# The last layer's end-of-pass meeting moved to the head of the next round, in a two-layer hybrid decoder on one core

## The chip, the core and the metric

The kernel runs on one core of one Trainium2 chip, as one program in which five engines run their own instruction streams: TensorE (PE in the profile), VectorE (DVE), ScalarE (ACT), GpSimd (POOL) and SyncE (SP). The metric is the device time of one execution in microseconds (us); the time before is the median of three runs. A profiled execution is a run of its own, and its span reaches from its first to its last recorded instruction.

## What is computed

Two layers over 512 tokens of width 1024, in fp32. Each adds the output of three groups of heads to `x`, and then a mixture of experts in which each token goes to two of sixteen gated experts:

```python
for l in range(DEPTH):                       # DEPTH = 2
    h = rms_norm(x, norm1_g[l])
    ...                                      # retention, block-sparse and memory heads
    x = x + jnp.concatenate([y_ret, y_moba, y_mem], axis=-1) @ w_out[l]
    x = x + hier_moe(rms_norm(x, norm2_g[l]), ...)

# hier_moe: the best group of 4, then the best 2 of its 4 experts
for e in range(N_EXPERTS):                   # 16
    hid = jax.nn.silu(t @ w_gate[e]) * (t @ w_up[e])
    out = out + combine[:, e:e + 1] * (hid @ w_down[e])
```

## The kernel before

Matrix products are taken in three parts, each operand being split into a high and a low part. SP loads weights in units of 512 KB, ACT makes a unit's high part (`expert_hi`), DVE its low part (`expert_lo`), and PE multiplies.

The experts of a layer run in **passes**. One pass gives each expert a table of 128 slots and runs the experts in turn: POOL gathers an expert's tokens from DRAM (`gather_dma`) into `xg`, PE, ACT and DVE turn them and apply the expert, ACT writes the result to `ysb` (`results`), and POOL scatters it to the DRAM tensor `pair_rows` (`scatter`). If some expert has more than 128 tokens, further passes, here called rounds, run in the same loop (`Fori(0, rounds)`, up to four); the number of rounds is read at the end of the first pass (`rounds_of`). In this run there is one pass in each layer (POOL scatters 31 times: 16 in the first layer and 15 in the last, whose last expert is added straight from PSUM). What only a second round needs stands at the loop's head under `If(r > 0)`, and the other branch is nearly empty.

The order on each engine is the order of the code, and semaphores tie the engines together. At the end of every pass four things stand that serve the next one:

- the **slot table of the next round**: DVE subtracts 128 from every position and marks the slots (L1560 and `mark_slots`, L1401); PE turns the marks into a table in PSUM by eight matmuls (`slot_table`, L1964); DVE reads it into token and pair numbers (`read_slots`, L1407 to L1414);
- the **meeting**: PE, ACT and DVE each add one to `s_arrive` (`arrive`, L459) and wait for `s_go` (`depart`, L462, at L2080, L1032 and L1590); POOL waits for the three arrivals (L737), clears the range of semaphores of a pass (L739) and adds one to `s_go` (L741);
- the **memory rows**: POOL loads `mem` (1 MB) into `mem_rows` (`load_memory`, L582, shown as `proj<-in_mem`), which the next layer's attention reads;
- the loop's own count and branch (DVE L1458, PE L1972, ACT L933, POOL L668).

In the last layer the end of the pass also makes the result. POOL reads `pair_rows` back in eight transfers of 512 KB (L730) into `early`; DVE adds each to `x` (`add_pairs`, L1536); ACT and DVE split the last expert's result (`own_hi` L1029, `own_lo` L1571); PE puts its rows on their tokens (`direct`, L2064 and L2065), and DVE adds these (`add_last`, L1547). SP stores each quarter of `x` as soon as it is done (L575), and waits for the four stores. L70 is the program's end, where every engine has an instruction named DRAIN and all then wait for one another; L2131 is the same at the start. L370 is `apart`, a marker that follows a wait.

Of the kernel before, what the change touches and what calls it, by code (L numbers as in the profile page):

```python
# [22 lines left out]
NT = SEQ // 128  # L23
# [41 lines left out]
def build(nc, a, out):  # L65
# [4 lines left out]
    with ctx:  # L70
# [297 lines left out]
        def apart(eng):  # L368

            eng.sem_inc(s_apart, 1)  # L370
# [90 lines left out]
        def depart(eng, p):  # L461
            eng.wait_ge(s_go, p + 1)  # L462


        @block.sync
        def _(sp):
# [113 lines left out]
        def _(pool):  # L580
            def load_memory():
                pool.dma_start(mem_rows, a["mem"][0].rearrange("(t p) d -> p t d", p=128)).then_inc(s_memx, 16)  # L582
# [19 lines left out]
            for layer in range(DEPTH):  # L602
# [65 lines left out]
                with pool.Fori(0, rounds) as r:  # L668
                    p = pool.snap(passes, min_val=0, max_val=NT * DEPTH)
                    stored = [former + r * 128, former + r * (112 if layer == DEPTH - 1 else 128)]  # L670

                    def gather(i, col):

                        pool.tensor_copy(tok_now[:, i, :], slot_tok[:, bass.ds(col, 1)]).then_inc(s_last, 1)

                    def gather_dma(i, rows):
                        pool.indirect_dma_start(
                            out=xg[:, i, :], out_offset=None, in_=h2_d,
                            in_offset=bass.IndirectOffsetOnAxis(ap=rows, axis=0),
                            bounds_check=SEQ - 1, oob_is_err=False).then_inc(s_xg[i], 16)  # L680

                    def landed(i, count):
                        pool.wait_ge(s_yst[i], count)
                        pool.sem_inc(s_yfree, 1)

                    def scatter(i, e2, col):

                        pool.tensor_copy(pair_now[:, i, :], slot_pair[:, bass.ds(col, 1)]).then_inc(s_pair, 1)
                        pool.wait_ge(s_pair, e2 + (i + 1))
                        apart(pool)  # L690
                        pool.wait_ge(s_ye, e2 + (i + 2))
                        apart(pool)
                        pool.indirect_dma_start(  # L693
                            out=y_d, out_offset=bass.IndirectOffsetOnAxis(ap=pair_now[:, i, :], axis=0),
                            in_=ysb[:, i, :], in_offset=None,
                            bounds_check=2 * SEQ - 1, oob_is_err=False).then_inc(s_yst[i], 16)

                    pool.sem_inc(s_yfree, 1)
                    pool.wait_ge(s_memx, p * 16 + 16)
                    apart(pool)  # L700
                    with pool.If(r > 0):
                        gather_dma(0, slot_tok[:, 0:1])
                    with pool.Else():
                        pool.dma_start(spare[:, :], a["const_pack"][0:16, 0:2]).then_inc(s_xg[0], 16)
                    gather_dma(1, slot_tok[:, 1:2])
                    pool.wait_ge(s_rounds, layer + 1)
                    apart(pool)
                    pool.reg_mov(rounds, rounds_of(pool))
                    with pool.Fori(0, E_N // 2 - 1) as pair:
                        e2 = pool.snap(pair * 2)  # L710
                        for i in range(2):
                            pool.wait_ge(s_xgt, e2 + (i + 1))
                            apart(pool)
                            gather(i, pair * 2 + (i + 2))
                            pool.wait_ge(s_last, e2 + (i + 1))
                            apart(pool)
                            gather_dma(i, tok_now[:, i, :])
                            landed(1 - i, stored[1 - i] + (pair * 16 + 16))
                            scatter(i, e2, pair * 2 + i)
                    if layer < DEPTH - 1:  # L720
                        landed(1, stored[1] + 8 * E_N)
                    scatter(0, E_N - 2, E_N - 2)
                    if layer == DEPTH - 1:
                        pool.wait_ge(s_yst[1], stored[1] + 8 * E_N)
                        apart(pool)
                        pool.wait_ge(s_yst[0], stored[0] + 8 * E_N)
                        apart(pool)
                        for q in LAST_ORDER:
                            r0 = SEQ * (q % 2) + 128 * (q // 2)
                            pool.dma_start(early[:, q, :], y_d[r0:r0 + 128, :]).then_inc(s_yg[q], 16)  # L730
                    pool.wait_ge(s_xgt, E_N)
                    load_memory()
                    if layer < DEPTH - 1:
                        pool.wait_ge(s_yst[0], stored[0] + 8 * E_N)
                        apart(pool)
                        scatter(1, E_N - 2, E_N - 1)
                    pool.wait_ge(s_arrive, p * 3 + 3)  # L737
                    apart(pool)
                    pool.sem_clear(range(s_first.num, s_last.num + 1))  # L739
                    pool.sem_inc(s_go, 1)  # L740
                    pool.reg_add(passes, passes, 1)  # L741


# [1 line left out]
        def _(sc):  # L745
# [15 lines left out]
            for layer in range(DEPTH):  # L761
# [171 lines left out]
                with sc.Fori(0, rounds) as r:  # L933
                    p2 = sc.snap(passes, min_val=0, max_val=NT * DEPTH)
                    base_p = sc.snap(layer * U_ATT + U_ATT + p2 * U_PASS), ring(), False
                    sc.sem_inc(s_ye, 1)
                    with sc.If(r > 0):
                        for n in range(NW):
                            expert_hi(sc, base_p, n)
                    with sc.Else():  # L940
                        sc.nop()

                    def rows_hi(i, count):
                        sc.wait_ge(s_xgt, count)
# [74 lines left out]
                    if layer < DEPTH - 1:  # L1019
                        results(E_N, 0, end[0], U_FIRST + U_E + FT)  # L1020
                        sc.wait_ge(s_ye, E_N + 1)
                        arrive(sc)
                    else:
                        sc.wait_ge(s_ye, E_N)
                        arrive(sc)
                        sc.wait_ge(s_used, end[0] + (U_FIRST + U_E + FT + NW))
                        apart(sc)
                        for q in range(2):
                            sc.activation(own_hi[:, 512 * q:512 * q + 512], bank[2 + q][:, :], ACT.Copy)\  # L1029
                                .then_inc(s_own_hi, 1)  # L1030
                    depart(sc, p2)
                    sc.reg_add(loaded, loaded, (U_PASS - NS) * per_unit)  # L1032
                    sc.reg_add(passes, passes, 1)

# [2 lines left out]
        def _(dv):  # L1037
# [27 lines left out]
            for layer in range(DEPTH):  # L1065
# [388 lines left out]
                chain(dv.tensor_tensor(wtok[:, 0, :], td[:, :], gw[:, :], ALU.mult))  # L1454
                chain(dv.tensor_tensor(wtok[:, 1, :], wtok[:, 0, :], te[:, :], ALU.mult))

                dv.reg_mov(rounds, 1)
                with dv.Fori(0, rounds) as r:  # L1458
                    p2 = dv.snap(passes, min_val=0, max_val=NT * DEPTH)
                    base_p = dv.snap(layer * U_ATT + U_ATT + p2 * U_PASS)  # L1460
                    with dv.If(r > 0):
                        for n in range(NW):
                            expert_lo(dv, base_p, n)
                        first_rows_lo()
# [92 lines left out]
                    hidden_lo(E_N)  # L1557
                    dv.reg_mov(rounds, rounds_of(dv))

                    dv.tensor_scalar(pos[:, :, :], pos[:, :, :], -128.0, None, ALU.add).then_inc(s_tail, 1)  # L1560
                    dv.wait_ge(s_tail, 1)
                    for q in range(2):
                        mark_slots(q, s_tail_at)
                    if layer == DEPTH - 1:
                        for k in range(4):
                            add_pairs(k)
                        for q in range(2):
# [13 lines left out]
                    dv.wait_ge(s_tail_tab, 1)  # L1581
                    read_slots(bank[5][:, 0:E_N * VALS], s_tail, s_tail, 1,
                               (s_pair, E_N - 1 if layer == DEPTH - 1 else E_N))
                    dv.wait_ge(s_tail, 5)
                    dv.wait_ge(s_htl, E_N)
                    if layer < DEPTH - 1:
                        dv.sem_inc(s_xd, NT)
                    arrive(dv)
                    depart(dv, p2)
                    dv.reg_add(passes, passes, 1)  # L1590


# [1 line left out]
        def _(pe):  # L1594
# [50 lines left out]
            for layer in range(DEPTH):  # L1645
# [326 lines left out]
                with pe.Fori(0, rounds) as r:  # L1972
# [49 lines left out]
                        gate_up(i, base_e, n0 + 9, 5, 3)  # L2022

                    with pe.If(r > 0):
                        pe.wait_ge(s_xd, p2 * NT + NT)
                        apart(pe)
                        pe.wait_ge(s_xg[0], p2 * 128 + 16)
# [28 lines left out]
                    slot_table(bank[5][:, 0:E_N * VALS], s_tail_at, 1, s_tail_tab)  # L2056
                    pe.wait_ge(s_used, end + (U_FIRST + U_E + FT + NW))
                    arrive(pe)

                    def direct(t, half):  # L2060

# [5 lines left out]
                    if layer == DEPTH - 1:  # L2067
# [11 lines left out]
                    depart(pe, p2)  # L2079
                    pe.reg_add(passes, passes, 1)  # L2080


# [59 lines left out]
```

## Time and profile before

| what | us |
|---|---|
| median of three runs (lowest, highest) | 1144.54 (1143.12, 1145.28) |
| profiled execution: its own time | 1147.08 |
| profiled execution: its span | 1145.3 |
| PE, DVE, ACT, POOL busy in the span | 1094.8, 897.8, 732.3, 183.5 |

The profiled execution's own time is 1.8 us longer than its span, and 2.5 us above the median of the runs. Busy time is an average over stages: what is said of one stage is read from that stage's rows. Times in rows are counted from the span's start.

### The profile page before, as it was taken

What the parts mean: (1) busy time and instruction counts of PE and PEld (TensorE: products, weight loads), DVE (VectorE), ACT (ScalarE), POOL (GpSimd) and SP (SyncE); (2) the same over time, 40 slices, a digit from 0 to 9 for tenths busy, and PEclk for the clock granted to TensorE, in tenths of its full rate; (3) what the DMA queues carried; (4) which work ended last, traced back from release to release, by engine and by line L of the source; (5) the groups of instructions that cost most, each with busy time, mean ns of one, the idle gap of its engine ahead of it and who ended that gap; (6) DMA issues with size and microseconds to landing.
All of it is one profiled execution on the core that took longest, in us unless ns stands there. A gap on an engine that the chain in (4) does not pass through costs nothing.

```text
span 1145.3 us, 18345 instructions
## 1 busy us (share of the span) xinstructions
PE 1094.8 (96%) x5639; PEld 916.5 (80%) x5639; DVE 897.8 (78%) x1355; ACT 732.3 (64%) x1044; POOL 183.5 (16%) x232
## 2 busy tenths in 40 slices
PE   7999999999999999999879999999999999999994
PEld 6887888888888888888668878888878888888873
DVE  5468776658999999999574787673789999999986
ACT  5735433425898888888554454441378898888870
POOL 1100402001121221221210005100012121121201
PEclk9999999999999999999989999999899999999997
DMA  9522111219999979999773121212499996999976
GB/s 358 168 74 74 56 56 65 92 38 346 371 375 390 361 265 382 386 393 384 261 249 111 54 94 48 74 32 98 152 343 376 377 376 264 356 384 391 381 286 257
DMA packets 121218, 274.81 MB, mean 240 GB/s; under 512 B 13164, under 2 KB 13404, under 8 KB 121024
## 3 DMA queue, kind: packets, MB, share of 16 engines
q1 hardware_dynamic: 106976, 240.25, 56.8%
q0 software_dynamic: 14176, 33.79, 7.9%
q8 instruction: 29, 0.48, 0.2%
q14 instruction: 37, 0.30, 0.1%
HBM read 267.41 MB, written 22.54 MB: 253 GB/s over the span
## 4 chain that ended last, share of the span: by engine, by line
PE 78%; DVE 12%; DMA 4%; issue 2%; ACT 1%; POOL 1%; POOLq 0%; DVEq 0%; SPq 0%; ACTq 0%
PE bank L1605 21%; PE bank L1607 21%; PE bank L1606 21%; PE bank L1637 2%; DVE w_lo L447 2%; PE bank L1979 2%; PE bank L1833 1%; PE bank L1998 1%; PE bank L1773 1%; PE bank L1767 1%; DMA proj<-pair_rows 1%; PE bank L1879 1%; DMA xg<-h_scratch,slot_tok 1%; PE bank L1929 1%; DVE proj L1120 1%
## 5 line engine op out<-in xcount | busy, mean ns | idle before, releaser
L441 DVE TENSOR_TENSOR w_lo<-stage,w_hi 128x1024 fp32r<-128x1024 f32 x244 | 293.5, 1220 | 8.9 <-ACT w_hi L436 1.5
L436 ACT ACTIVATE w_hi<-stage 128x1024 fp32r<-128x1024 f32 x236 | 246.4, 1059 | 42.4 <-PE bank L1607 42.4
L1605 PE MATMUL bank<-w_hi,hT_hi 128*128 128x512 f32 x384 | 156.4, 407 | 2.3 <-DVE mq_both L1147 1.3
L1607 PE MATMUL bank<-w_hi,hT_lo 128*128 128x512 f32 x384 | 150.3, 391 | 0.0
L1606 PE MATMUL bank<-w_lo,hT_hi 128*128 128x512 f32 x384 | 149.6, 390 | 0.0
L441 DVE TENSOR_TENSOR more_lo<-stage,more_hi 128x1024 fp32r<-128x1024 f32 x124 | 146.0, 1218 | 2.4 <-ACT more_hi L436 1.4
L436 ACT ACTIVATE more_hi<-stage 128x1024 fp32r<-128x1024 f32 x124 | 127.7, 1061 | 14.0 <-PE bank L1607 14.0
L1605 PE MATMUL bank<-w_hi,xgT_hi 128*128 128x512 f32 x264 | 103.3, 391 | 1.1 <-DVE xgT_lo L1439 1.1
L1607 PE MATMUL bank<-w_hi,xgT_lo 128*128 128x512 f32 x264 | 102.8, 390 | 0.0
L1606 PE MATMUL bank<-w_lo,xgT_hi 128*128 128x512 f32 x264 | 102.7, 389 | 0.0
L1605 PE MATMUL bank<-more_hi,xgT_hi 128*128 128x512 f32 x248 | 101.9, 411 | 0.0
L447 DVE SCALAR_TENSOR_TENSOR w_lo<-stage,g_cols,w_hi 128x512 fp32r<-128x512 f32 x96 | 70.5, 782 | 39.7 <-ACT w_hi L401 38.8
L401 ACT ACTIVATE w_hi<-stage,g_cols 128x512 fp32r<-128x512 f32 x96 | 63.5, 719 | 55.1 <-PE bank L1607 52.4
L1605 PE MATMUL bank<-w_hi,hidT_hi 128*128 128x512 f32 x248 | 97.3, 393 | 0.3
L1607 PE MATMUL bank<-more_hi,xgT_lo 128*128 128x512 f32 x248 | 97.2, 392 | 0.0
L1606 PE MATMUL bank<-more_lo,xgT_hi 128*128 128x512 f32 x248 | 96.8, 390 | 0.0
L1607 PE MATMUL bank<-w_hi,hidT_lo 128*128 128x512 f32 x248 | 96.6, 389 | 0.0
L1606 PE MATMUL bank<-w_lo,hidT_hi 128*128 128x512 f32 x248 | 96.5, 389 | 0.0
L693 POOL DMA_INDIRECT pair_rows<-ysb,pair_now x31 | 31.6, 1020 | 345.4 <-PE bank L1979 164.7
L1605 PEld LDWEIGHTS bank<-w_hi,hT_hi 128*128 128x128 f32 x384 | 72.3, 188 | 16.9 <-issue 2.9
L1607 PEld LDWEIGHTS bank<-w_hi,hT_lo 128*128 128x128 f32 x384 | 72.1, 188 | 15.8
L1606 PEld LDWEIGHTS bank<-w_lo,hT_hi 128*128 128x128 f32 x384 | 72.4, 189 | 12.7
(285 smaller groups left out, 2053.4 us busy)
## 6 DMA issues: line engine op xcount, KB each, us to landing
stage<-in_w_exp_up SPq DMA_DIRECT2D x124, 512.0 KB, 6.2
stage<-in_w_exp_gate SPq DMA_DIRECT2D x122, 512.0 KB, 6.2
stage<-in_w_exp_down SPq DMA_DIRECT2D x122, 512.0 KB, 6.0
stage<-in_w_in SPq DMA_DIRECT2D x40, 512.0 KB, 6.1
stage<-in_w_out SPq DMA_DIRECT2D x16, 512.0 KB, 3.7
stage<-in_w_mem_kv SPq DMA_DIRECT2D x8, 512.0 KB, 7.3
h_scratch<-act POOLq DMA_DIRECT2D x8, 512.0 KB, 2.9
early<-pair_rows POOLq DMA_DIRECT2D x8, 512.0 KB, 7.2
```

The costliest lines, as they stand in the source:

```text
L401: ins = eng.activation(w_hi[:, n % NW, part_], stage[:, n % NS, part_], ACT.Copy, scale=gain)
L436: eng.activation(x_hi[n % NX], src, ACT.Copy).then_inc(s_hi, 1)
L441: eng.tensor_tensor(x_lo[n % NX], src, x_hi[n % NX].bitcast(f32), ALU.subtract).then_inc(s_lo, 1)
L447: ins = eng.scalar_tensor_tensor(out=w_lo[:, n % NW, part_], in0=stage[:, n % NS, part_], scalar=gain, in1=w_hi[:, n % NW, part_].bitcast( ...
L693: pool.indirect_dma_start(out=y_d, out_offset=bass.IndirectOffsetOnAxis(ap=pair_now[:, i, :], axis=0), in_=ysb[:, i, :], in_offset=None, b ...
L1120: chain(dv.tensor_tensor(v3, v3, bc(rstdq[:, col:col + H].unsqueeze(2), [128, H, DH]), ALU.mult))
L1605: pe.matmul(dst, l_hi, r_hi, start=start, stop=False)
L1606: pe.matmul(dst, l_hi, r_lo, start=False, stop=False)
L1607: return pe.matmul(dst, l_lo, r_hi, start=False, stop=stop)
L1637: ins = pe.transpose(bank[b][:, 128 * q:128 * q + 128], src(q), ident)
L1767: ins = pe.matmul(o[:, 256 + 64 * h:320 + 64 * h], probsT[:, j % 2, 256 * g + 128 * k:256 * g + 128 * k + 128], cv[:, k, 64 * h:64 * h + 6 ...
L1979: ins = pe.transpose(bank[4 + k // 4][:, 128 * (k % 4):128 * (k % 4) + 128], xg[:, i, 128 * k:128 * k + 128], ident)
```

## The change

In the last layer (`layer == DEPTH - 1`) alone, the marks, the table, its reading and the meeting leave the end of the pass. They now stand at the loop's head under `If(r > 0)`, on DVE, PE, ACT and POOL, so that they run only if there is another round. POOL's `load_memory()` and its wait for `s_xgt` are left out of the last layer, and so is its wait for `s_memx` at the head. In both layers two increments at the loop's head move behind the `If`: POOL's of `s_yfree` and ACT's of `s_ye`.

```diff
+        def meet(eng, passes):
+            arrive(eng)
+            eng.wait_ge(s_go, eng.snap(passes, min_val=1, max_val=NT * DEPTH))
+            apart(eng)
...
-                    pool.sem_inc(s_yfree, 1)
-                    pool.wait_ge(s_memx, p * 16 + 16)
-                    apart(pool)
+                    if layer < DEPTH - 1:
+                        pool.wait_ge(s_memx, p * 16 + 16)
+                        apart(pool)
                     with pool.If(r > 0):
+                        if layer == DEPTH - 1:
+                            pool.wait_ge(s_arrive, pool.snap(passes, min_val=1, max_val=NT * DEPTH) * 3)
+                            apart(pool)
+                            clear()
                         gather_dma(0, slot_tok[:, 0:1])
...
+                    pool.sem_inc(s_yfree, 1)
                     gather_dma(1, slot_tok[:, 1:2])
...
-                    pool.wait_ge(s_xgt, E_N)
-                    load_memory()
                     if layer < DEPTH - 1:
+                        pool.wait_ge(s_xgt, E_N)
+                        load_memory()
                         pool.wait_ge(s_yst[0], stored[0] + 8 * E_N)
                         apart(pool)
                         scatter(1, E_N - 2, E_N - 1)
-                    pool.wait_ge(s_arrive, p * 3 + 3)
-                    apart(pool)
-                    pool.sem_clear(range(s_first.num, s_last.num + 1))
-                    pool.sem_inc(s_go, 1)
+                        pool.wait_ge(s_arrive, p * 3 + 3)
+                        apart(pool)
+                        clear()
...
                     with dv.If(r > 0):
+                        if layer == DEPTH - 1:
+                            mark_tail()
+                            read_tail(bank[5], E_N - 1)
+                            meet(dv, passes)
...
                     with pe.If(r > 0):
+                        if layer == DEPTH - 1:
+                            slot_table(bank[5][:, 0:E_N * VALS], s_tail_at, 1, s_tail_tab)
+                            meet(pe, passes)
```

`mark_tail` and `read_tail` are the old lines under a name, and `clear` is the clearing with its increment of `s_go`; ACT's `meet` stands likewise at its `If`.

POOL's last rows before, from the last scatter to the program's end:

```order
L693 DMA pair_rows<-ysb,pair_now 1024x1024 [waits s_pair,s_ye]
L724 ISA
L726 ISA [waits s_yst1]
L730 DMA early<-pair_rows 128x1024 [waits s_yst0]
L730 DMA early<-pair_rows 128x1024 x7
L582 DMA proj<-in_mem 128x2x1024 [waits s_xgt]
L737 ISA
L739 ISA [waits s_arrive]
L741 ISA
L668 COMPARE_AND_BRANCH
L70 UNCONDITIONAL_BRANCH
```

And now, with the line numbers of the changed kernel (its L744 is the old L730):

```order
L698 DMA pair_rows<-ysb,pair_now 1024x1024 [waits s_pair,s_ye]
L738 ISA
L740 ISA [waits s_yst1]
L744 DMA early<-pair_rows 128x1024 [waits s_yst0]
L744 DMA early<-pair_rows 128x1024 x7
L754 ISA
L673 COMPARE_AND_BRANCH
L70 UNCONDITIONAL_BRANCH
```

Between the eight reads and the program's end POOL has neither the load of the memory rows nor the wait for the three arrivals.

DVE's last rows before, from the adds of the last token tile:

```order
L1547 SCALAR_TENSOR_TENSOR x<-bank,prod,x 128x512 [waits s_direct]
L1547 SCALAR_TENSOR_TENSOR x<-bank,prod,x 128x512
L1407 TENSOR_REDUCE slot_n<-bank 128x16 [waits s_tail_tab]
L1408 TENSOR_REDUCE slot_n<-bank 128x16
L1412 TENSOR_SCALAR slot_tok<-slot_n 128x16 [waits s_tail,s_pair]
L1414 TENSOR_SCALAR slot_pair<-slot_n 128x16 [waits s_tail]
L462 REGISTER_ALU [waits s_tail,s_htl]
L1590 ISA [waits s_go]
L1458 COMPARE_AND_BRANCH
L70 UNCONDITIONAL_BRANCH
```

And now:

```order
L1572 REGISTER_ALU
L1574 REGISTER_ALU [waits s_sum]
L1578 SCALAR_TENSOR_TENSOR x<-bank,prod,x 128x512 [waits s_direct]
L1578 SCALAR_TENSOR_TENSOR x<-bank,prod,x 128x512
L1615 ISA
L1485 COMPARE_AND_BRANCH
L70 UNCONDITIONAL_BRANCH
```

The table's reading and the wait for `s_go` are gone from behind the last add, so that DVE goes from the add to the program's end. The marks are likewise gone from ahead of DVE's first `add_pairs`.

POOL's rows at the head of the last layer's loop before:

```order
L668 UNCONDITIONAL_BRANCH [waits s_h2st,s_slot]
L668 ISA
L699 ISA
L701 COMPARE_AND_BRANCH [waits s_memx]
L677 DMA xg<-h_scratch,slot_tok 128x1024
L701 UNCONDITIONAL_BRANCH
L704 DMA spare<-in_const_pack 16x2
L703 UNCONDITIONAL_BRANCH
L677 DMA xg<-h_scratch,slot_tok 128x1024
```

And now:

```order
L673 UNCONDITIONAL_BRANCH [waits s_h2st,s_slot]
L710 COMPARE_AND_BRANCH
L712 ISA
L704 ISA [waits s_arrive]
L682 DMA xg<-h_scratch,slot_tok 128x1024
L710 UNCONDITIONAL_BRANCH
L717 DMA spare<-in_const_pack 16x2
L716 UNCONDITIONAL_BRANCH
L682 DMA xg<-h_scratch,slot_tok 128x1024
```

The clearing stands in the branch for a further round, and the first round's branch jumps over two more rows.

## Rows read from the trace of the kernel before

**Rows 1.** The page: share of the chain that ended last, by engine.

```profile
PE 78%; DVE 12%; DMA 4%; issue 2%; ACT 1%; POOL 1%; POOLq 0%; DVEq 0%; SPq 0%; ACTq 0%
```

**Rows 2.** The chain that ended last, its end: start us, us, what.

```profile
1119.21 7.63 DMA early<-pair_rows
...
1138.79 0.08 DVE slot_pair L1414
```

**Rows 3.** SyncE's waits, 1128 to 1147 us: total us, times, longest us.

```profile
SPq L70 <- PEq L70: 4.0, 1, 4.0
SPq L70 <- DMA out_x<-x: 2.3, 1, 2.3
```

**Rows 4.** Line L70, the program's end: ns min/median/max, first to last start in us.

```profile
L70 POOLq EVENT_SEMAPHORE  x2: 17/17/17, 1145.1 to 1145.2; - x2
...
L70 POOLq DRAIN  x1: 5303/5303/5303, 1139.8 to 1139.8; - x1
L70 DVEq DRAIN  x1: 17/17/17, 1139.8 to 1139.8; - x1
...
L70 SPq DRAIN  x1: 13/13/13, 1141.3 to 1141.3; - x1
```

**Rows 5.** Line L2131, the program's start, same columns.

```profile
L2131 POOLq DRAIN  x1: 183/183/183, 0.3 to 0.3; - x1
```

**Rows 6.** Timeline of DVE, 1116 to 1140 us: start, us, instruction [idle before].

```profile
1119.27 0.17 DVE L1560 TENSOR_SCALAR pos<-pos 128x8 f32<-128x8 f32 x1
1119.48 1.29 DVE L1401 TENSOR_TENSOR probs<-slots,pos 128x512 bf16<-128x512 f32 x2
1120.81 2.53 DVE L1536 SCALAR_TENSOR_TENSOR x<-early,prod,x 128x1024 f32<-128x1024 f32 x2
1124.47 2.49 DVE L1536 SCALAR_TENSOR_TENSOR x<-early,prod,x 128x1024 f32<-128x1024 f32 x2 [1.13 <-DMA early<-pair_rows]
1126.88 1.28 DVE L1571 TENSOR_TENSOR own_lo<-bank,own_hi 128x512 fp32r<-128x512 f32 x2
...
1135.67 2.72 DVE L1547 SCALAR_TENSOR_TENSOR x<-bank,prod,x 128x512 f32<-128x512 f32 x4
```

**Rows 7.** Timeline of POOL, 1090 to 1146 us, its last two rows.

```profile
1117.07 4.27 POOL L730 DMA_DIRECT2D early<-pair_rows  x8 [2.81 <-DMA pair_rows<-ysb,pair_now]
1121.29 0.77 POOL L582 DMA_DIRECT2D proj<-in_mem  x1
```

**Rows 8.** Line L730, the eight reads: landing times in us.

```profile
L730 POOL DMA_DIRECT2D early<-pair_rows x8: 557/566/573, 1117.1 to 1120.8; - x8
...
DMA to landing us min/median/max: 3.6/7.2/9.8
```

**Rows 9.** Line L575, the four stores: landing times in us.

```profile
L575 SPq DMA_DIRECT2D out_x<-x x4: 332/335/351, 1132.1 to 1138.5; - x4
...
DMA to landing us min/median/max: 2.6/2.6/2.6
```

**Rows 10.** Stretches: us, busy of PE, PEld, DVE, ACT, POOL, granted clock, DMA share, GB/s.

```profile
1119.20:1124.90 5.70, 5.60 (x26) 4.47 (x27) 4.43 (x6) 0.00 (x0) 2.86 (x6) 1.00 0.98 372
1124.90:1128.80 3.90, 1.46 (x14) 1.18 (x14) 3.90 (x5) 1.09 (x2) 0.00 (x0) 1.00 1.02 414
1128.90:1132.20 3.30, 3.30 (x9) 2.03 (x8) 3.21 (x5) 0.00 (x0) 0.00 (x0) 0.50 0.88 361
```

**Rows 11.** Timeline of PE, 1124.8 to 1134 us.

```profile
1124.86 0.41 PE L1964 MATMUL bank<-marks,probs 128*128 128x64 bf16 x8
1127.71 0.47 PE L2064 MATMUL bank<-own_hi,tok_at 128*128 128x512 f32 x1 [2.44 <-DVE own_lo L1571]
```

**Rows 12.** The waits of 840 to 850 us, at the head of the last layer's pass.

```profile
PE bank L1979 <- DMA xg<-h_scratch,slot_tok: 0.9, 1, 0.9
```

**Rows 13.** Line L701, POOL's branch at the loop's head.

```profile
L701 POOLq COMPARE_BRANCH  x2: 55/56/58, 273.4 to 836.6; - x2
```

**Rows 14.** Tile early, all instructions: landing times in us, the shortest first.

```profile
DMA to landing us min/median/max: 1.6/7.1/12.5
```

More of the change, by code:

```diff
@@ L696, in scatter, with clear @@
                             bounds_check=2 * SEQ - 1, oob_is_err=False).then_inc(s_yst[i], 16)
-                    pool.sem_inc(s_yfree, 1)
-                    pool.wait_ge(s_memx, p * 16 + 16)
-                    apart(pool)
+                    def clear():
+                        pool.sem_clear(range(s_first.num, s_last.num + 1))
+                        pool.sem_inc(s_go, 1)
+                    if layer < DEPTH - 1:
+                        pool.wait_ge(s_memx, p * 16 + 16)
+                        apart(pool)
                     with pool.If(r > 0):
+                        if layer == DEPTH - 1:
+                            pool.wait_ge(s_arrive, pool.snap(passes, min_val=1, max_val=NT * DEPTH) * 3)
+                            apart(pool)
+                            clear()
                         gather_dma(0, slot_tok[:, 0:1])
@@ L935, in _ @@
                     base_p = sc.snap(layer * U_ATT + U_ATT + p2 * U_PASS), ring(), False
-                    sc.sem_inc(s_ye, 1)
                     with sc.If(r > 0):
+                        if layer == DEPTH - 1:
+                            meet(sc, passes)
                         for n in range(NW):
@@ L941, in _ @@
                         sc.nop()
+                    sc.sem_inc(s_ye, 1)
                     def rows_hi(i, count):
@@ L1024, in _ @@
                         sc.wait_ge(s_ye, E_N)
-                        arrive(sc)
                         sc.wait_ge(s_used, end[0] + (U_FIRST + U_E + FT + NW))
@@ L1030, in _ @@
                                 .then_inc(s_own_hi, 1)
-                    depart(sc, p2)
+                    if layer < DEPTH - 1:
+                        depart(sc, p2)
                     sc.reg_add(loaded, loaded, (U_PASS - NS) * per_unit)
@@ L1455, in _, with mark_tail, read_tail @@
                 chain(dv.tensor_tensor(wtok[:, 1, :], wtok[:, 0, :], te[:, :], ALU.mult))
+                def mark_tail():
+                    dv.tensor_scalar(pos[:, :, :], pos[:, :, :], -128.0, None, ALU.add).then_inc(s_tail, 1)
+                    dv.wait_ge(s_tail, 1)
+                    for q in range(2):
+                        mark_slots(q, s_tail_at)
+                def read_tail(b, copied):
+                    dv.wait_ge(s_tail_tab, 1)
+                    read_slots(b[:, 0:E_N * VALS], s_tail, s_tail, 1, (s_pair, copied))
+                    dv.wait_ge(s_tail, 5)
+                    dv.wait_ge(s_htl, E_N)
                 dv.reg_mov(rounds, 1)
@@ L1558, in _ @@
                     dv.reg_mov(rounds, rounds_of(dv))
[L1560 to L1564, printed above, removed]
+                    if layer < DEPTH - 1:
+                        mark_tail()
+                    else:
                         for k in range(4):
@@ L1580, in _ @@
                         add_last(3)
[L1581 to L1585, printed above, removed]
                     if layer < DEPTH - 1:
+                        read_tail(bank[5], E_N)
                         dv.sem_inc(s_xd, NT)
-                    arrive(dv)
-                    depart(dv, p2)
+                        arrive(dv)
+                        depart(dv, p2)
                     dv.reg_add(passes, passes, 1)
@@ L2024, in _ @@
                     with pe.If(r > 0):
+                        if layer == DEPTH - 1:
+                            slot_table(bank[5][:, 0:E_N * VALS], s_tail_at, 1, s_tail_tab)
+                            meet(pe, passes)
                         pe.wait_ge(s_xd, p2 * NT + NT)
@@ L2055, in _ @@
                     pe.reg_mov(rounds, rounds_of(pe))
-                    slot_table(bank[5][:, 0:E_N * VALS], s_tail_at, 1, s_tail_tab)
-                    pe.wait_ge(s_used, end + (U_FIRST + U_E + FT + NW))
-                    arrive(pe)
+                    if layer < DEPTH - 1:
+                        slot_table(bank[5][:, 0:E_N * VALS], s_tail_at, 1, s_tail_tab)
+                        pe.wait_ge(s_used, end + (U_FIRST + U_E + FT + NW))
+                        arrive(pe)
                     def direct(t, half):
@@ L2078, in _ @@
                         direct(3, 1).then_inc(s_direct, 1)
-                    depart(pe, p2)
+                    if layer < DEPTH - 1:
+                        depart(pe, p2)
                     pe.reg_add(passes, passes, 1)
```

## The prediction

> **What bounds the kernel now.** I read five views, from the whole span to its end. The page first: PE holds 78% of the chain that ended last [rows 1], and its work in the expert passes isn't touched. So the change can pay only where PE is no longer the bound, which is the last 25 us, or at the head of the last layer's pass, where a branch is lengthened.
>
> The chain's end comes second. Behind the eight reads it goes through DVE, and it stops at DVE's last reading of the slot table, at 1138.87 (1138.79 + 0.08) [rows 2]. The span is 1145.3. So 6.4 us lie behind the last piece of work that this view can follow, and a reader who stops here misses them.
>
> SyncE's waits and the rows of the program's end fill that gap, and they are the ones to look at longest. SP waits 2.3 us for its stores and then 4.0 us more for "PEq L70" [rows 3]. That name is a trap: L70 is where all engines meet. The rows of L70 say who is late. DVE's DRAIN begins at 1139.8 and takes 17 ns, SP's begins at 1141.3 and takes 13 ns, and POOL's begins at 1139.8 and takes 5303 ns, to 1145.1; POOL's two closing semaphore rows come right behind it, at 1145.1 and 1145.2 [rows 4]. So POOL ends the program, 3.8 us after SP had nothing left to do.
>
> Why does POOL come to its DRAIN only at 1139.8? Its last transfer was issued at 1122.06 (1121.29 + 0.77) [rows 7]. From then on it stood in the wait for three arrivals. DVE's arrival is the last, since it reads the slot table after its last add, which ends at 1138.39 (1135.67 + 2.72) [rows 6]; the reading ends at 1138.87, and clearing and departing take the rest to 1139.8.
>
> **The change, part by part.**
>
> *The meeting leaves POOL's tail: -3.8 us.* In the new order POOL goes from the eight reads straight to the program's end. Their issue ends at 1121.34 (1117.07 + 4.27) [rows 7], so DRAIN begins at about 1121.4. If it costs 5.3 us from its start, it ends at 1126.7. If it first waits for POOL's own transfers, the last of which lands at 1130.6 (1120.8 + 9.8) [rows 8], and then takes its 5.3 us, it ends at 1135.9. Both are before SP is ready, with 5.4 us to spare in the worse case. SP's end is not touched by the meeting: its last store is issued at 1138.5 and lands 2.6 us later [rows 9], and its DRAIN is at 1141.3. What follows POOL's DRAIN now (1145.1 to the span's end, 0.2 us) will follow SP's: 1141.3 + 0.2 = 1141.5. Against 1145.3 that is -3.8. DVE is no rival for being last: with its last add at 1138.39 it arrives 2.9 us before SP.
>
> *DVE's marks ahead of the adds: 0, bounds 0 and -0.1.* They take from 1119.27 to 1120.77 (1.5 us) and the first add starts at 1120.81 [rows 6]. The cover is the first read's landing, 3.6 us after its issue at 1117.07, at 1120.7 [rows 7, 8]. Without the marks DVE waits there instead. If the rows were there already, it would be worth 1.5 us.
>
> *DVE's reading of the table: nothing further.* Its 0.5 us stand behind the last add, and SP's last store starts from that add. What the reading delayed was POOL, and that is in the first term.
>
> *PE's table: 0, bounds -0.1 and +1.0.* Eight matmuls, 0.41 us at 1124.86; then PE idles until 1127.71, for `own_lo` [rows 11]. The idle time grows by 0.4 us. The risk is in the clock. It was granted at 1.00 (2.4 GHz) from 1124.9 to 1128.8, where PE was busy for 1.46 of 3.9 us, and at 0.50 (1.2 GHz) from 1128.9 to 1132.2 [rows 10], in the middle of `direct`. If less work ahead of it brought the fall forward, the first matmuls of `direct`, which DVE's first `add_last` waits for, would be slower: some five of them by at most 0.2 us (the 0.47 of the first against about twice that at half the clock, less what overlaps), so +1.0. I take 0, since the matmuls that go are short.
>
> *The memory rows: 0, bounds 0 and -1.1.* 1 MB is issued behind the eight reads on the same queue [rows 7]. The DMA engines are at 0.98 to 1.02 busy meanwhile [rows 10], and DVE does wait for a read, 1.13 us ahead of its third add [rows 6]. If the load took bandwidth from the reads, taking it away gives those 1.13 us back, at most: from 1124.47 on DVE has no idle time that is named. But the eight reads hold 4.2 MB, which at 414 GB/s [rows 10] need 10.1 us; from about 1120 that is 1130, and the last lands at 1130.6. They fill the time by themselves, so I take 0. The stores do not meet the load either: all four land in 2.6 us [rows 9].
>
> *The head of the last layer's pass: 0, bounds -0.2 and +1.6.* POOL loses a wait and an increment ahead of its branch and makes the increment later. Each costs about 0.1 us. PE does wait here, 0.9 us for the rows of POOL's second gather [rows 12], so what POOL gains or loses is on the path one for one. The branch jumps farther. Before, it took 55 to 58 ns [rows 13]. If its target has to be fetched, that costs about a short transfer, of which the shortest in the trace took 1.6 us [rows 14].
>
> *The rest.* ACT's increment behind its `If` comes long before PE's first `down` needs it. ACT, PE and DVE lose their waits for `s_go`, with nothing queued behind but the end.
>
> **The sum**: 1147.08 - 3.8 = 1143.3 for a profiled execution. The runs' median is 2.5 us below the profiled time, so I carry the difference over: 1144.54 - 3.8 = **1140.7**.
>
> **Two rules weighed against this.** First the row: four engines' DRAINs cost nothing here and POOL's costs 5.3 us at the end [rows 4] and 0.18 us at the start [rows 5]. So its cost is not fixed, and the term rests on its being 5.3 us in runs that aren't profiled too.
> The Trainium skill, VectorE: DVE Perf Modes, section The DRAIN you can't avoid, has a DRAIN around the kernel as a constant of about 12 ns on all five engines. By that figure SP alone would end the program before as after, and the sum would be 1144.5. The rows of DVE and SP agree with it (17 and 13 ns), POOL's does not. That is rival 1 in its extreme.
>
> Second the row: POOL's branch of 55 to 58 ns shows no fetch [rows 13]. The Trainium skill, Runtime: NRT & Kernel Launch, section Instruction fetch mechanics, says that a taken branch to a target outside the two pages held has to wait until that page is fetched. This speaks against lengthening a branch's body, and it is rival 3; no run here has shown such a wait at this branch.
>
> **The rivals.**
>
> 1. *POOL's DRAIN is not what the timed runs wait for.* The profiled time is 2.5 us above the median; if all of that were DRAIN, it would last 2.8 us in a timed run, end at 1142.6, and gain 1.3: 1143.2. If its end hangs on the end of everything instead (it comes 4.0 us after the last store's landing at 1141.1), or if nothing of it is there without a profile, nothing changes: 1144.5. For it: a DRAIN of 0.18 us exists. Against it: POOL issues no store, and nothing in the rows ties the two.
> 2. *The reads land sooner.* The whole 1.1 us ahead of the third add: 1139.6. For it: the load is issued between the second and the third read's use. Against it: the reads' own bytes.
> 3. *The longer branch costs a fetch at the head.* +1.6: 1142.3.
> 4. *Slower: DRAIN holds up POOL's transfers.* POOL now enters DRAIN at 1121.4, with seven of its eight reads still to land. In the trace before, it only waited for semaphores while its transfers moved. If they stand still while DRAIN lasts, DVE's third add, and all behind it, comes 5.3 us later: +5.3 - 3.8 = +1.5, 1146.0. It decides from a pause of 3.8 us on, and beyond 6.1 us the change is slower by more than 0.2%. Against it: the DMA engines were busy while POOL did nothing.
>
> **How the numbers follow.** Likeliest 0.60, at 1140.0 to 1141.8 by the small bounds; rival 1 0.18 (half near 1143.2, half at 1144.5); rival 2 0.09; rival 3 0.07; rival 4 0.06. The range 1139.4 to 1143.4 holds the likeliest, rivals 2 and 3 and half of rival 1, 0.85 less what scatter takes. 0.2% is 2.3 us, about what this measurement can tell from no change (its three runs lie 2.2 us apart). Below 1142.25: the likeliest, rival 2 and half of rival 3, 0.73. Within: the other half, rival 1 and most of rival 4, 0.23. Above 1146.8: 0.04.
>
> **What would show it.** Right: POOL's DRAIN begins near 1121.4 of the old count and no longer ends last; SP's wait at L70 shrinks from 4.0 us to near 0; DVE's first add still waits for the first read; the span is about 1141.5. Wrong: DRAIN still ends some 4 us after the last store; DVE's third add moves; PE's wait for the second gather grows beyond 0.9 us; the span falls by 3.8 us but the median doesn't.

## The result

| | before | changed kernel |
|---|---|---|
| median of six runs each (us) | 1143.83 | 1139.72 |
| lowest, highest | 1141.09, 1145.28 | 1138.65, 1142.40 |
| ratio, 95% interval | | 0.9960 [0.9942, 0.9978] |
| a second comparison: median of 17 and of 5 runs | 1145.65 | 1140.56 |
| ratio, 95% interval | | 0.9953 [0.9940, 0.9966] |
| span of the profiled execution | 1145.3 | 1137.4 |
| from the issue of POOL's last scatter to the span's end | 32.0 | 27.9 |

The change makes the kernel 4.1 us faster in the first comparison and 5.1 us in the second. One of the ten runs of `touch` below took 1568.43 us and stays out of its ratio. The two profiles differ by more, 7.9 us, and only 4.1 of that lies in the tail. To see this, count from a row that both have. POOL's last scatter is issued at 1113.26 before and at 1109.45 now, so 3.8 us are gone before the tail begins.

Those 3.8 us are not the change's. `early_drain` below, in which nothing ahead of the tail differs from before, issues the same scatter at 1109.56. The next rows are two stretches between the passes, first of before, then of the changed kernel; the columns are those of [rows 10].

```profile
575.00:583.20 8.20, 5.87 (x19) 5.02 (x20) 6.22 (x8) 2.42 (x4) 2.56 (x8) 0.58 1.03 416
821.00:829.00 8.00, 7.54 (x38) 7.55 (x39) 5.33 (x25) 3.52 (x8) 0.53 (x1) 0.57 0.97 342
844.00:1113.00 269.00, 267.29 (x1261) 220.65 (x1262) 248.22 (x251) 232.61 (x273) 49.05 (x54) 1.00 0.95 359
```

```profile
575.00:583.20 8.20, 7.50 (x34) 6.53 (x35) 7.29 (x9) 3.99 (x7) 1.19 (x6) 0.79 1.05 402
821.00:829.00 8.00, 8.00 (x69) 7.99 (x69) 5.26 (x29) 1.80 (x4) 0.53 (x1) 0.79 0.94 348
840.00:1109.00 269.00, 267.11 (x1260) 220.47 (x1261) 248.53 (x251) 232.45 (x273) 51.81 (x54) 1.00 0.96 360
```

In the two short stretches, between the passes, TensorE was granted 0.58 and 0.57 on average before, and 0.79 in both now, and no code of these stretches was changed. POOL's scatters date the lead. It is 1.2 us at the first layer's first scatter (299.98 before, 298.81 now) and 1.1 at its last (562.14, 561.04), and 3.8 at the last layer's first (863.34, 859.55). So 2.7 of the 3.8 us arise between these last two, where the two stretches lie, and the rest ahead of the first pass. That the clock makes the 2.7 is likely, not shown, as no run sets it. The last layer's pass itself, the third row, holds the same work in the same time (1261 and 1260 matmuls in 269 us). The same scatter is issued at 1111.82 and 1109.84 in two more profiles of the changed kernel, so two profiles compare only from a common row on.

Now the tail. These are the changed kernel's rows at the program's end, columns as in [rows 4].

```profile
L70 POOLq EVENT_SEMAPHORE  x2: 17/17/17, 1137.2 to 1137.3; - x2
L70 POOLq DRAIN  x1: 12927/12927/12927, 1116.4 to 1116.4; - x1
L70 ACTq DRAIN  x1: 907/907/907, 1121.5 to 1121.5; - x1
L70 PEldq DRAIN  x1: 1197/1197/1197, 1128.4 to 1128.4; - x1
L70 DVEq DRAIN  x1: 2120/2120/2120, 1132.2 to 1132.2; - x1
...
L70 SPq DRAIN  x1: 13/13/13, 1137.2 to 1137.2; - x1
```

POOL's DRAIN is longer than before, 12.9 us against 5.3 [rows 4], and costs nothing. It begins at 1116.4 and ends at 1129.3, 7.9 us before SP's at 1137.2. A long row is no price; its end against the last engine's end is. SyncE's waits of the tail say the same, columns as in [rows 3]:

```profile
SPq L70 <- DMA out_x<-x: 2.3, 1, 2.3
SPq L70 <- PEq L70: 0.2, 1, 0.2
```

SP's wait for the others was 4.0 us and is 0.2. Its wait for its last store is the old 2.3, so SP now ends the program. DVE's timeline, columns as in [rows 6], shows that the adds were not helped:

```profile
1116.99 1.28 DVE L1567 SCALAR_TENSOR_TENSOR x<-early,prod,x 128x1024 f32<-128x1024 f32 x1 [1.63 <-DMA early<-pair_rows]
1118.87 1.28 DVE L1567 SCALAR_TENSOR_TENSOR x<-early,prod,x 128x1024 f32<-128x1024 f32 x1 [0.59 <-DMA early<-pair_rows]
1120.51 2.52 DVE L1567 SCALAR_TENSOR_TENSOR x<-early,prod,x 128x1024 f32<-128x1024 f32 x2 [0.36 <-DMA early<-pair_rows]
...
1131.57 2.72 DVE L1578 SCALAR_TENSOR_TENSOR x<-bank,prod,x 128x512 f32<-128x512 f32 x4
```

The marks are gone, and DVE spends their 1.5 us, and 0.1 more, waiting for the first read. It waits for the second and the third too. POOL's and the reads' own rows are as before, with the load of the memory rows gone:

```profile
1109.45 1.00 POOL L698 DMA_INDIRECT pair_rows<-ysb,pair_now  x1 [17.93 <-ACT ysb L980]
1113.27 4.26 POOL L744 DMA_DIRECT2D early<-pair_rows  x8 [2.82 <-DMA pair_rows<-ysb,pair_now]
```

```profile
DMA to landing us min/median/max: 3.6/7.1/9.7
```

### The profile page after: what moved, and what is told of

It reads as the page before. It is cut to its first block, busy times and chain, and to the rows that moved or that the text cites. A ratio compares the mean times of both kernels' runs of the same rounds, so it can differ in the third digit from the quotient of the medians.

```text
span 1137.4 us, 18310 instructions
## 1 busy us (share of the span) xinstructions
PE 1094.2 (96%) x5631; PEld 916.2 (81%) x5631; DVE 895.2 (79%) x1348; ACT 732.1 (64%) x1044; POOL 186.9 (16%) x231
## 4 chain that ended last, share of the span: by engine, by line
PE 79%; DVE 13%; DMA 3%; issue 3%; ACT 1%; POOL 0%; DVEq 0%; POOLq 0%; SPq 0%; ACTq 0%
PE bank L1630 21%; PE bank L1632 21%; PE bank L1631 21%; DVE w_lo L447 3%; PE bank L1662 3%; PE bank L2004 2%; PE bank L1858 2%; PE bank L2023 1%; PE bank L1798 1%; PE bank L1792 1%; DMA xg<-h_scratch,slot_tok 1%; PE bank L1954 1%; PE bank L1904 1%; DMA proj<-in_mem 1%; DVE proj L1135 1%
## 5 line engine op out<-in xcount | busy, mean ns | idle before, releaser
L1632 PEld LDWEIGHTS bank<-w_hi,hT_lo 128*128 128x128 f32 x384 | 72.1, 188 | 15.8
```

The lines of the kernel that those rows point to most:

```text
L1632: return pe.matmul(dst, l_lo, r_hi, start=False, stop=stop)
```

## The experiments

**The theories.** Theory A: the gain is the meeting alone. It kept POOL from its DRAIN until 1139.8, and a DRAIN entered that late holds the program up for 5.2 to 5.3 us. Theory B: the gain comes from the memory rows, whose load is out of the reads' way or out of DRAIN's. What is left open by A is what DRAIN's 5.3 us are.

Since the head of the tail moves from profile to profile, this table counts everything from the issue of POOL's last scatter. "Third read" is its landing, which DVE's third add waits for; the DRAINs of SP and POOL are the rows of L70, SP's by its start, which lasts 13 ns (all us).

| kernel | load | third read | SP's DRAIN | POOL's DRAIN: begins, lasts, ends |
|---|---|---|---|---|
| before | yes | 11.1 | 28.0 | 26.5, 5.3, 31.8 |
| touch | yes | 11.0 | 27.8 | 26.3, 5.3, 31.6 |
| no_load | no | 10.8 | 27.6 | 26.1, 5.2, 31.3 |
| no_load_2 | no | 11.6 | 28.7 | 27.2, 5.2, 32.5 |
| late_drain | no | 12.1 | 29.5 | 29.5, 5.2, 34.7 |
| changed kernel | no | 10.9 | 27.7 | 6.9, 12.9, 19.9 |
| after_again | no | 10.5 | 27.3 | 6.9, 12.7, 19.6 |
| after_third | no | 11.6 | 28.3 | 6.9, 13.5, 20.4 |
| table_kept | no | 10.4 | 27.2 | 6.9, 12.3, 19.3 |
| meeting_only | yes | 11.5 | 29.0 | 7.4, 15.7, 23.1 |
| load_back | yes | 11.0 | 27.9 | 7.4, 15.8, 23.2 |
| load_back_2 | yes | 11.2 | 28.0 | 7.4, 15.5, 22.9 |
| early_drain | yes | 11.4 | 28.8 | 27.2, 0.05, 27.3 |
| sp_reads | no | 10.4 | 27.1 | -0.1, 5.6, 5.6 |

**meeting_only**: the kernel before with the meeting alone moved to the head of a next round; table and load stay at the end. The two increments at the loop's head move with it.

```diff
-                    pool.wait_ge(s_arrive, p * 3 + 3)
+                    if layer < DEPTH - 1:
+                        pool.wait_ge(s_arrive, p * 3 + 3)
... (its clearing, and arrive and depart of DVE, ACT and PE likewise; under If(r > 0) as in the change)
```

> The kernel before with one part of the change alone: the last layer's meeting stands at the head of a next round; the slot table (marks, matmuls, reading) and the load of the memory rows stay at the end of the pass. The tail is counted from the issue of POOL's last scatter to the span's end: 32.0 us in the kernel before, 27.9 us in the changed one. Theory A (the whole gain is POOL's DRAIN leaving the program's end): tail 27.9 to 28.3, POOL's DRAIN begins about 9 us after that scatter and ends before SP's, ratio 0.996. Theory B (the load of the memory rows holds the end, by its traffic or by what DRAIN has to wait for): tail 30 or more, DRAIN ends last still.

Measured: 1141.20 us against 1145.69, ratio 0.9962 [0.9949, 0.9975]. Its interval overlaps both of the whole change's.

```profile
L70 POOLq DRAIN  x1: 15721/15721/15721, 1117.6 to 1117.6; - x1
...
L70 SPq DRAIN  x1: 13/13/13, 1139.2 to 1139.2; - x1
```

POOL's DRAIN row begins at 1117.6, shortly ahead of the row of the load's issue (1118.20), lasts 15.7 us, to 1133.3 (1117.6 + 15.7), and is done 5.9 us before SP. The stretch came out at 29.2 us, above the 27.9 to 28.3 expected: the third read landed at 11.5. The meeting alone gives the gain, within what the intervals tell.

**no_load**: the kernel before without the last layer's load, the meeting in its old place.

```diff
-                    pool.wait_ge(s_xgt, E_N)
-                    load_memory()
                     if layer < DEPTH - 1:
+                        pool.wait_ge(s_xgt, E_N)
+                        load_memory()
```

> The kernel before without the load of the memory rows in the last layer (it has no reader); meeting and slot table stay at the end of the pass. Theory A: tail 32.0 as before, DRAIN 5.3 us, ratio 1.000. Theory B: tail 28 to 30, because DRAIN has no 1 MB transfer behind it or the reads land up to 1.1 us sooner. Also told apart: if DRAIN's 5.3 us grow with POOL's transfers at the end, it falls to about 4.7 (eight of nine) and the tail to 31.4.

Measured: 1144.70 us, ratio 0.9994 [0.9982, 1.0006]: no change that shows. The DRAIN stays last:

```profile
L70 POOLq DRAIN  x1: 5222/5222/5222, 1136.0 to 1136.0; - x1
...
L70 SPq DRAIN  x1: 13/13/13, 1137.5 to 1137.5; - x1
```

This DRAIN is 0.08 us shorter than with the load, not the 0.6 that one transfer in nine would make. So the load is neither what makes a late DRAIN long nor, by the table, what the reads lack. Theory B falls.

**late_drain**: the changed kernel, with one wait of POOL for SP's stores ahead of the program's end.

```diff
+            pool.wait_ge(s_out, 16 * NT)
```

> The changed kernel, and POOL waits for SP's four stores before it comes to the program's end. Nothing else changes. Theory A1 (DRAIN costs 5.3 us from whenever POOL enters it, also with no load of memory rows and long after its transfers): DRAIN begins at SP's end, 27.7 us into the tail, and the tail is 33.1. Theory A2 (DRAIN only waits for POOL's own transfers, and 2.6 us behind the last landing): everything has landed for 10 us, DRAIN takes 0.2 us or less, tail 27.9 as in the changed kernel.

Measured: 1146.96 us, ratio 1.0006 [0.9993, 1.0018]: the gain is gone with everything else of the change kept.

```profile
L70 SPq DRAIN  x1: 13/13/13, 1139.0 to 1139.0; - x1
L70 POOLq DRAIN  x1: 5212/5212/5212, 1139.0 to 1139.0; - x1
```

Both begin together and POOL's takes 5.2 us. The stretch came out at 35.0 us rather than 33.1. The rest is not DRAIN: the third read landed at 12.1, the latest of all, and SP came to its end only at 29.5.

**sp_reads**: the changed kernel with the eight reads issued by SP.

```diff
-                            pool.dma_start(early[:, q, :], y_d[r0:r0 + 128, :]).then_inc(s_yg[q], 16)
...
+                        sp.dma_start(early[:, q, :], y_d[r0:r0 + 128, :]).then_inc(s_yl[q], 16)
```

> The changed kernel with the eight reads of the pair rows issued by SP instead of POOL, on semaphores of their own. SP's stores of the same size land 2.6 us after their issue, POOL's first read 3.6 us, and POOL spent 0.6 us between the scatter's landing and its first issue. So the first read lands 1.0 to 1.5 us sooner; DVE's adds follow, up to where own_hi is ready. Theory A: tail 26.9 (26.5 to 27.4). Rival: the reads' stream or PE's last product sets the adds, tail 27.9.

Measured: 1139.73 us, ratio 0.9943 [0.9925, 0.9962], the lowest of all; its interval overlaps the changed kernel's, so it is not shown to beat it.

```profile
L70 POOLq DRAIN  x1: 5639/5639/5639, 1111.8 to 1111.8; - x1
```

```profile
1115.20 4.40 SPq L545 DMA_DIRECT2D early<-pair_rows  x8
```

Here DRAIN begins while the last scatter is in flight and ends at 1117.4, 2.3 us behind its landing at 1115.11. The transfers of SP that follow don't hold it. So DRAIN hangs on POOL's own transfers. The first read lands 0.8 us sooner than in the changed kernel (6.6 against 7.4 in the table's count), where 1.0 to 1.5 were expected.

**early_drain**: the kernel before, meeting at the end, with one DRAIN more behind POOL's last issue.

```diff
+                    if layer == DEPTH - 1:
+                        pool.drain()
                     pool.wait_ge(s_arrive, p * 3 + 3)
```

> The kernel before, with one DRAIN more on POOL: in the last layer, right behind the issue of the eight reads and of the memory rows and ahead of the wait for the three arrivals. The meeting stays at the end of the pass. If DRAIN's 5.2 us are work that is done once and that an early DRAIN can take over (settling what the scatters and gathers left), the early one lasts to 2 or 3 us behind POOL's last landing (about 10 us, beside the reads), the one at L70 becomes short (under 0.5 us), the stretch from the issue of the last scatter to the span's end falls from 32.0 to about 28, and the ratio to the kernel before is about 0.9965. If every DRAIN of POOL costs 5.2 us at that place in the program, the one at L70 still takes 5.2, the stretch stays at 32 and the ratio is 1.000.

Measured: 1140.91 us against 1145.65, ratio 0.9966 [0.9954, 0.9979]. The row of the added DRAIN, and those of the program's end:

```profile
L738 POOLq DRAIN  x1: 15862/15862/15862, 1116.8 to 1116.8; - x1
```

```profile
L70 POOLq DRAIN  x1: 47/47/47, 1136.8 to 1136.8; - x1
...
L70 SPq DRAIN  x1: 13/13/13, 1138.3 to 1138.3; - x1
```

This is the run that says most of what the 5.3 us are. The first DRAIN takes 15.9 us beside the reads and the load, and the one at the end, 4.2 us later, takes 47 ns. So the first DRAIN does something that no second one finds to do; POOL's mere waiting for 17 us, as in before, does not do it. That it is work left over from POOL's transfers is argued, not shown: with none before it DRAIN took 0.18 us [rows 5], and a late one takes 5.30 us in the two profiles with the load and 5.21 to 5.22 in the three without. No run has a DRAIN late in the program with POOL's transfers gone. The stretch is 29.0 us, with the third read at 11.4, where about 28 was expected. One line gives what the whole move of the meeting gives, within the intervals.

**touch**: the kernel before with a small fill by POOL right ahead of the end.

```diff
+                    if layer == DEPTH - 1:
+                        pool.memset(spare[:, :], 0.0).then_inc(s_pad, 1)
```

> The kernel before, with a tiny fill of 16x2 elements by POOL behind the clearing of the semaphores, right ahead of the program's end. If the 5.2 us are a wake-up of POOL's cores from a long wait, which any work of theirs would pay, the fill (or the wait for it) takes them and DRAIN is short; if they belong to DRAIN alone, the fill takes some 0.1 us and DRAIN stays at 5.2. Either way the ratio is about 1.000; the two rows tell.

Measured: 1145.66 us, ratio 1.0002 [0.9992, 1.0012]. POOL's row and its DRAIN:

```profile
1137.68 0.09 POOL L742 MEMSET spare<- 16x2 f32 x1 [17.34 <-DVEq L459]
```

```profile
L70 POOLq DRAIN  x1: 5303/5303/5303, 1137.8 to 1137.8; - x1
```

The fill takes 0.09 us after 17.3 us of waiting, so POOL needs no wake-up. The 5.3 us belong to DRAIN.

**table_kept**: the changed kernel with the next round's slot table back at the end of the pass.

```diff
-                    if layer < DEPTH - 1:
-                        mark_tail()
-                    else:
+                    mark_tail()
+                    if layer == DEPTH - 1:
... (slot_table on PE and read_tail behind the last add likewise)
```

> The changed kernel, with the slot table of a next round back at the end of the last layer's pass (DVE's marks ahead of the adds, PE's eight matmuls, DVE's reading behind the last add), while the meeting stays at the head of a next round. If the table is free, as the prediction has it (its marks beside the first read's landing, its reading beside the last store), the stretch from the last scatter's issue to the end is that of the changed kernel, 27.9 us within a few tenths, and the ratio is about 0.996. If the marks or the reading are on the path, the stretch grows by 1.3 us (the marks) or 0.5 us (the reading) and the ratio is 0.997.

Measured: 1140.39 us, ratio 0.9958 [0.9944, 0.9972]: the table is free within what can be told. DVE's timeline:

```profile
1115.89 1.29 DVE L1416 TENSOR_TENSOR probs<-slots,pos 128x512 bf16<-128x512 f32 x2
1117.31 2.60 DVE L1565 SCALAR_TENSOR_TENSOR x<-early,prod,x 128x1024 f32<-128x1024 f32 x2
1120.20 2.54 DVE L1565 SCALAR_TENSOR_TENSOR x<-early,prod,x 128x1024 f32<-128x1024 f32 x2 [0.29 <-DMA early<-pair_rows]
```

The marks end at 1117.18 (1115.89 + 1.29), the first read landed at 1117.16, and the first add starts 0.15 us behind that landing, as in the changed kernel (1116.99 after 1116.84). The cover just suffices. For the third read DVE waits again.

**after_again**, the changed kernel once more, unaltered, is the second comparison of the table at the top.

> The changed kernel once more, unaltered, for the size of the gain and the spread of the tail: the prediction had a ratio of 0.9967 (3.8 of 1144.54), the first comparison gave 0.996. If the tail's 4.1 us is the whole gain, the ratio is 0.9964 and the stretch from the last scatter's issue to the end is again 27.9 us within 0.6 (the reads' landings scatter); if something ahead of the tail gains too, the ratio lies below 0.9955.

The stretch was 27.6 us, within the spread expected, and the ratio 0.9953 lies just below the line drawn, with an interval that holds 0.9964. It doesn't settle whether something ahead of the tail gains as well.

**load_back, load_back_2, no_load_2, after_third**: four single profiles, for the third read. The first two are the changed kernel with the load put back behind the reads; the others are repeats.

> The changed kernel with the load of the memory rows (1 MB, behind the eight reads) put back; nothing else. One look at the third read, since its landing sets DVE's third add and so SP's end: with the load it landed 7.1 to 7.7 us after the first read's issue in four kernels (before, touch, early_drain, meeting_only), without it 6.6 to 7.1 in four and 8.3 in one. If the load delays the third read, it lands after 7.1 to 7.7 here and the stretch from the last scatter's issue to the end is 28.2 to 29.2; if the landing only scatters, anything from 6.6 to 8.3 can be seen, and the stretch is 16.8 to 17.5 us behind that landing either way.

> The same kernel as load_back, a second look at the third read: 7.1 to 7.7 us after the first read's issue if the load delays it, anything from 6.6 to 8.3 if the landing only scatters.

> The kernel before without the load once more, a second look at the third read (2.05 us behind the second in the first look): 6.6 to 7.1 us after the first read's issue if the load is what delays it, anything from 6.6 to 8.3 if the landing only scatters. POOL's DRAIN again 5.2 us and last.

> The changed kernel, a third look at the third read (7.10 and 6.73 us after the first read's issue in the first two): 6.6 to 7.1 if the load is what delays it, anything from 6.6 to 8.3 if the landing only scatters. POOL's DRAIN ends 2 to 3 us behind the last read's landing.

Measured: third reads at 7.2 and 7.4 us behind the first read's issue with the load, at 7.8 and 7.7 without. The table holds them all, from the scatter's issue: with the load 11.0 to 11.5 in six profiles (mean 11.2), without it 10.4 to 12.1 in the seven in which POOL reads (mean 11.1). The load delays nothing that can be told from this; the landing scatters, by 1.7 us, and SP's end follows it, 16.8 to 17.5 us behind in every profile. The wait that a late one makes stands ahead of DVE's third add, as in after_third:

```profile
1121.53 2.52 DVE L1567 SCALAR_TENSOR_TENSOR x<-early,prod,x 128x1024 f32<-128x1024 f32 x2 [1.01 <-DMA early<-pair_rows]
```

## Why the prediction came out as it did

The direction was right, and so was the cause named for it, POOL's late DRAIN; the time, 1139.72, lies within the range, near its low end. The step that failed is the first term, in two ways: its picture of when an early DRAIN ends, and its size, -3.8 us where the two comparisons measured 4.1 and 5.1. The forecast of 1140.7 was 1.0 us too high: 0.7 came from the base (1144.54 for 1143.83) and 0.3 from this term. Step by step:

- *"The meeting leaves POOL's tail: -3.8 us."* The mechanism holds: meeting_only gives the gain, late_drain takes it away, no_load leaves the time of before where it is, and table_kept that of the change. This is also the term that was mis-sized: the two comparisons measured 4.1 and 5.1 us, in ratios 0.9960 and 0.9953 where -3.8 makes 0.9967. That ratio lies inside the first interval and just above the second. In the tail of one profile, the distance from SP's DRAIN to the end of POOL's is 3.8 us (before, touch) and 3.7 (no_load, no_load_2), so the term was read rightly. But SP's own end varies with the third read, from 27.1 to 29.5 us behind the last scatter's issue, and the two profiles happened to give 4.1. What the second comparison has beyond that, some 1 us, has not been found. The last layer's pass, from its first gather to its last scatter, takes 274.8 us before and 274.9 to 275.0 in the three profiles of the changed kernel, and that scatter is issued from 1109.6 to 1113.3 in the five profiles with POOL's meeting in its old place and from 1109.5 to 1112.7 in the nine others. So the profiles show no gain ahead of the tail.
- *Its picture of DRAIN* failed. It gave two ends, 5.3 us after the start or 5.3 us after the last read's landing. DRAIN began 6.9 us behind the scatter's issue, 1.2 us before the predicted place (its row starts at 1116.37, ahead of the issue rows of the last two reads, from 1116.47 on), and ended in between, 2.6 us after the last landing (2.6 in all four profiles with the reads last, 2.7 after the load's landing in the four with the load last). The price of a late DRAIN is not paid behind the last transfer when DRAIN is there already. Nothing hung on it: 7.9 us were left to spare, where the worse of the two ends left 5.4.
- *Base*: "The runs' median is 2.5 us below the profiled time, so I carry the difference over." The median of before came out at 1143.83 and 1145.65 in the two comparisons, on both sides of 1144.54, so it held within its scatter; in the first it makes 0.7 us of the miss. The forecast span of 1141.5 came out at 1137.4, of which 3.8 us lie ahead of the tail.
- *Marks, 0*: right, with the cover as named. In table_kept the marks end 0.02 us behind the first read's landing, and the first add is no later for it.
- *DVE's reading and PE's table, 0*: right by table_kept. The risk feared for the clock, a fall brought forward, did not come about. The granted clock fell in the middle of `direct` before too [rows 10], and no sooner now. These are `direct`'s first matmuls over 0.6 us, the sixth before and the seventh now, against 0.39 to 0.49 for those ahead:

```profile
1129.01 0.63 PE L2065 MATMUL bank<-own_lo,tok_at 128*128 128x512 f32 x1
```

```profile
1125.25 0.61 PE L2093 MATMUL bank<-own_hi,tok_at 128*128 128x512 f32 x1
```

They start 15.75 and 15.80 us behind the last scatter's issue, and DVE's first `add_last`, at 1126.54 now, shows no idle time ahead of it.
- *Memory rows, 0, bound -1.1*: right by no_load (0.9994) and the third reads. The 1.13 us ahead of the third add [rows 6] lie within the read's own scatter: without the load DVE waits 1.01 there in after_third.
- *Head of the pass, 0*: right. POOL's branch takes 55 to 57 ns with its longer body, and PE's wait for the second gather is 0.7 us, against 0.9 [rows 12]. That wait is 0.6 to 0.9 in the fourteen profiles, in those with the old head as in those with the new, so no gain shows here either:

```profile
PE bank L2004 <- DMA xg<-h_scratch,slot_tok: 0.7, 1, 0.7
```

```profile
L710 POOLq COMPARE_BRANCH  x2: 55/56/57, 272.1 to 832.7; - x2
```

- *Rival 1*, DRAIN not in the runs that count: out, since late_drain loses and early_drain gains what the rows say. Its extreme was the Trainium skill, VectorE: DVE Perf Modes, section The DRAIN you can't avoid, with a constant of about 12 ns on all five engines. The row of SP agrees (13 ns); POOL's 5.2 and 5.3 us in the five profiles where it begins late do not, and the measurement decides. *Rival 2* is out by the third reads, *rival 3* by the branch's row. *Rival 4*, DRAIN holding up POOL's transfers, is out too: with DRAIN begun at 6.9 us behind the scatter's issue, the last read lands 17.2 behind it, and 17.3 before.

## What to carry to other kernels

Look at what the last row of each engine is at the program's end, not only at the chain of waits: a stall of 4 us here stood behind the last row that the chain shows. Where POOL has issued transfers, let it come to its DRAIN early, beside other work, or give it a DRAIN of its own there; a wait for something late, put ahead of the only DRAIN, moves what it costs, 5.3 us here, behind everything else. Compare two profiles from a common row on, and not by their spans: here half of the difference lay in stretches that nobody had touched.

## What the hardware showed that was not expected

- POOL's DRAIN does something that is done once, and behaves like work left by POOL's own transfers: 5.2 to 5.3 us when it begins 6.6 us or more after the last of them landed, 0.047 us when another DRAIN went before it, and 0.18 us at the program's start [rows 5]. Begun while transfers are in flight it ends 2.3 to 2.7 us after the last landing, however long it has lasted by then (5.6 us in sp_reads, 15.9 in early_drain). What it does, no row shows.
- The other engines' DRAINs can be long too, for a plain reason: in the changed kernel DVE's row begins at 1132.2, while its last adds still run, and ends with them at 1134.3 (1131.57 + 2.72); in table_kept, where it begins behind the last reading, it takes 17 ns.
- The third of eight reads of 512 KB on POOL's queue landed between 10.4 and 12.1 us after the scatter's issue, and at 10.5, 10.9 and 11.6 in three profiles of the same changed kernel; the first landed at 7.3 to 7.5. SP's issue brought the first to 6.6.
